# Routing of a mixture layer: the block table is made directly behind the block counts

**Trace summary.** How to read it: one execution, slowest core, us unless ns; L and a number is a source line. 1 busy time by engine, 2 the same in 40 slices (tenths; PEclk the granted TensorE clock), 3 DMA queues, 4 the chain that set the end, 5 groups by cost and what they waited for, 6 DMA issues and landing times.

```text
span 1359.4 us, 24531 instructions
## 1 busy us (share of the span) xinstructions
PE 1217.6 (90%) x7584; PEld 1062.1 (78%) x7584; DVE 761.6 (56%) x1101; ACT 675.0 (50%) x1071; POOL 332.7 (24%) x477
## 2 busy tenths in 40 slices
PE   7974999999789999999989999998999589999980
PEld 7974887878687997878778888887999578888860
DVE  6556676658254332322278888886413667676552
ACT  4332676657363322221267777775203247766652
POOL 4002365445321210000000010010001035555442
PEclk8997999999899999999999999999999799999995
DMA  8435999898562534545664445441503289999857
GB/s 296 163 120 201 304 338 332 241 305 268 124 229 62 168 104 130 156 126 154 172 195 136 132 132 143 126 125 56 189 8 159 92 322 302 332 327 292 267 152 264
DMA packets 101050, 263.21 MB, mean 194 GB/s; under 512 B 17475, under 2 KB 37579, under 8 KB 100944
## 3 DMA queue, kind: packets, MB, share of 16 engines
q1 hardware_dynamic: 84128, 211.06, 45.8%
q0 software_dynamic: 16672, 50.37, 15.4%
q10 hardware_dynamic: 144, 0.52, 0.1%
HBM read 262.40 MB, written 71.83 MB: 246 GB/s over the span
## 4 chain that ended last, share of the span: by engine, by line
PE 78%; issue 6%; DVE 5%; ACT 4%; DMA 3%; SPq 2%; POOL 1%; DVEq 0%; POOLq 0%; ACTq 0%
PE ps L421 19%; PE ps L423 18%; PE ps L422 18%; PE ps L1625 6%; PE ps L1895 4%; PE ps L1911 2%; PE ps L1882 2%; PE ps L1912 2%; PE ps L1883 2%; PE ps L1641 2%; PE ps L1771 1%; PE ps L1920 1%; SPq L694 1%; DMA h<-h_d 1%; DMA xg<-xn_d,idx_now 1%
## 5 line engine op out<-in xcount | busy, mean ns | idle before, releaser
L398 DVE TENSOR_TENSOR w_lo<-raw,w_hi 128x2048 fp32r<-128x2048 f32 x67 | 152.9, 2290 | 52.7 <-ACT w_hi L395 50.2
L421 PE MATMUL ps<-w_hi,xT_hi 128*128 128x512 f32 x368 | 151.5, 412 | 13.2 <-DVE w_lo L398 6.8
L423 PE MATMUL ps<-w_hi,xT_lo 128*128 128x512 f32 x368 | 145.7, 396 | 0.0
L422 PE MATMUL ps<-w_lo,xT_hi 128*128 128x512 f32 x368 | 144.3, 392 | 0.0
L395 ACT ACTIVATE w_hi<-raw 128x2048 fp32r<-128x2048 f32 x63 | 120.4, 1913 | 27.4 <-PE ps L423 26.8
L887 POOL TENSOR_TENSOR o_tok<-o_pair 128x256 f32<-128x256 f32 x32 | 23.6, 736 | 418.8 <-DVE o_pair L1550 418.8
L1123 ACT ACTIVATE group_hi<-ps 128x512 fp32r<-128x512 f32 (+2 forms) x192 | 87.6, 491 | 59.2 <-PE ps L1895 54.0
L1535 DVE TENSOR_REDUCE neg_max<-ps 128x1 f32<-128x1024 f32 (+7 forms) x128 | 96.6, 755 | 36.0 <-PE ps L1884 23.5
L1543 DVE TENSOR_TENSOR group_lo<-ps,group_hi 128x512 fp32r<-128x512 f32 (+2 forms) x192 | 100.4, 551 | 16.7 <-ACT group_hi L1123 15.2
L421 PE MATMUL ps<-hT_hi,w_hi 128*128 128x512 f32 x256 | 100.2, 392 | 2.2 <-issue 2.2
L423 PE MATMUL ps<-hT_hi,w_lo 128*128 128x512 f32 x256 | 99.7, 389 | 0.0
(11 more groups left out here) (271 smaller groups left out, 3318.7 us busy)
## 6 DMA issues: line engine op xcount, KB each, us to landing
raw<-in_w_gate SPq DMA_DIRECT2D x72, 512.0 KB
raw<-in_w_up SPq DMA_DIRECT2D x72, 512.0 KB
raw<-in_w_down SPq DMA_DIRECT2D x72, 512.0 KB
raw_third<-in_w_gate SPq DMA_DIRECT2D x32, 512.0 KB
raw_third<-in_w_up SPq DMA_DIRECT2D x32, 512.0 KB
raw_third<-in_w_down SPq DMA_DIRECT2D x32, 512.0 KB
h<-h_d SPq DMA_DIRECT2D x24, 512.0 KB, 4.6
xn_d<-xn SPq DMA_DIRECT2D x16, 512.0 KB, 2.7
```

Of the source, the lines that this page charges most:

```text
L398: dve.tensor_tensor(w_lo[:, s, :], src, w_hi[:, s, :].bitcast(F32), ALU.subtract).then_inc(lo_done[s], 1)
L421: pe.matmul(o, a_hi, b_hi, start=first, stop=False)
L422: pe.matmul(o, a_hi, b_lo, start=False, stop=False)
L423: return pe.matmul(o, a_lo, b_hi, start=False, stop=last)
```

**Old kernel.**

| | us |
|---|---|
| time, median of 3 | 1363.41 |
| the profiled execution, its time | 1361.21 |
| its span | 1359.4 |
| TensorE busy / VectorE busy | 1217.6 / 761.6 |
| mean granted TensorE clock | 0.96 of full |
| layer 0: first gather issued / first gate matmul | 111.96 / 121.34 |
| layer 1: first gather issued / first gate matmul | 1085.32 / 1094.88 |
| layer 0: second gather issued / its rows turned | 119.19 / 129.31 |
| layer 1: second gather issued / its rows turned | 1092.48 / 1101.12 |
| layer 0: first weight load of block 1 issued | 117.53 |

**Reference program.**

```python
g_idx = jnp.argmax(g_logits, axis=-1)
e_sel = jnp.take_along_axis(e_logits, g_idx[:, None, None], axis=1)[:, 0]
top_v, top_i = lax.top_k(e_sel, TOP_K)
top_w = jax.nn.softmax(top_v, axis=-1) * g_w
expert_id = g_idx[:, None] * EXPERTS_PER_GROUP + top_i
gates = jnp.sum(jax.nn.one_hot(expert_id, N_EXPERTS, dtype=jnp.float32) * top_w[..., None], axis=1)
hg = jnp.einsum('nd,edf->nef', t, w_gate)
hu = jnp.einsum('nd,edf->nef', t, w_up)
h = jax.nn.silu(hg) * hu * gates[:, :, None].astype(hu.dtype)
y = h.reshape(N, N_EXPERTS * D_EXPERT) @ w_down.reshape(N_EXPERTS * D_EXPERT, D)
```

**Patch.** VectorE makes the block table (and its `end` scan) right behind the block counts, the positions and `part`, in front of `blk_of`, `tok_of` and `slot_of`. SyncE waits for the token list before it issues block 2's weights. The operations themselves are the same.

```diff
         for b in range(1, 3):
+            if b == 2:
+                sp.wait_ge(tok_done, L + 1)
             load_block(b, (b, 0))
...
         do(dve.tensor_copy(m["part"][:, :, :], m["part_i"][:, :, :]))
+        do(dve.tensor_tensor_scan(m["end"][:, :], m["nb"][:, 1:1 + NE], m["zero"][:, :], 0.0, ALU.add, ALU.add))
+        cmp2 = m["cmp"][:, :].rearrange("p (b e) -> p b e", e=NE)
+        do(dve.tensor_tensor(cmp2, bc(iota_p[:, 0:NB].unsqueeze(2), [P, NB, NE]),
+                             bc(m["end"][:, :].unsqueeze(1), [P, NB, NE]), ALU.is_ge))
+        do(dve.tensor_reduce(m["tab"][:, 1, :], cmp2, AX.X, ALU.add))
+        do(dve.tensor_scalar(m["tab"][:, 0, :], m["tab"][:, 1, :], float(NE - 1), None, ALU.min))
...
+        dve.tensor_tensor(m["tab_i"][:, 0, :], m["of_i"][:, 0, :], m["of_i"][:, 1, :], ALU.add).then_inc(eid_done, 1)
+
         for t in range(2):
             dve.wait_ge(h_moved[t], 32 + 48 * L)
         do(dve.tensor_tensor(m["blk_of"][:, :, :], bc(iota_p[:, 0:NB].unsqueeze(1), [P, 2 * T, NB]),
...
-        do(dve.tensor_tensor_scan(m["end"][:, :], m["nb"][:, 1:1 + NE], m["zero"][:, :], 0.0, ALU.add, ALU.add))
         dve.wait_ge(tok_ps, L + 1)
         do(dve.tensor_copy(m["tok"][:, :], ps[:, 6, 256:256 + NB]))
         dve.scalar_tensor_tensor(out=m["tok_i"][:, :], in0=m["tok"][:, :], scalar=float(S),
                                  in1=ps[:, 6, 256 + NB:256 + 2 * NB], op0=ALU.add, op1=ALU.add).then_inc(tok_done, 1)
-        cmp2 = m["cmp"][:, :].rearrange("p (b e) -> p b e", e=NE)
...
-        dve.tensor_tensor(m["tab_i"][:, 0, :], m["of_i"][:, 0, :], m["of_i"][:, 1, :], ALU.add).then_inc(eid_done, 1)
```

More of the change, by code:

```diff
@@ L1261, in dve_moe @@
         do(dve.tensor_copy(m["part"][:, :, :], m["part_i"][:, :, :]))
[L1262 to L1271, removed]
         do(dve.tensor_tensor_scan(m["end"][:, :], m["nb"][:, 1:1 + NE], m["zero"][:, :], 0.0, ALU.add, ALU.add))
[L1274 to L1277, removed]
         cmp2 = m["cmp"][:, :].rearrange("p (b e) -> p b e", e=NE)
@@ L1296, in dve_moe @@
         dve.tensor_tensor(m["tab_i"][:, 0, :], m["of_i"][:, 0, :], m["of_i"][:, 1, :], ALU.add).then_inc(eid_done, 1)
+        for t in range(2):
+            dve.wait_ge(h_moved[t], 32 + 48 * L)
+        do(dve.tensor_tensor(m["blk_of"][:, :, :], bc(iota_p[:, 0:NB].unsqueeze(1), [P, 2 * T, NB]),
+                             bc(m["part"][:, 1, :].unsqueeze(2), [P, 2 * T, NB]), ALU.is_equal))
+        for j in range(2):
+            js = slice(j * T, (j + 1) * T)
+            dve.tensor_tensor(m["tok_of"][:, js, :, :], bc(m["blk_of"][:, js, :].unsqueeze(2), [P, T, 2, NB]),
+                              bc(tok_part[:, :, :].unsqueeze(3), [P, T, 2, NB]), ALU.mult)
+            dve.tensor_tensor(m["slot_of"][:, js, :], bc(iota_p[:, :].unsqueeze(1), [P, T, P]),
+                              bc(m["part"][:, 0, js].unsqueeze(2), [P, T, P]), ALU.is_equal).then_inc(slots_done, 1)
+        dve.wait_ge(tok_ps, L + 1)
+        do(dve.tensor_copy(m["tok"][:, :], ps[:, 6, 256:256 + NB]))
+        dve.scalar_tensor_tensor(out=m["tok_i"][:, :], in0=m["tok"][:, :], scalar=float(S),
+                                 in1=ps[:, 6, 256 + NB:256 + 2 * NB], op0=ALU.add, op1=ALU.add).then_inc(tok_done, 1)
         do(dve.tensor_reduce(m["m1"][:, :], es, AX.X, ALU.max))
```

**Forecast.** TensorE was taken to bound the kernel once a mixture layer runs. Floor 5.8 us, plus 2 and 1 for loads among gathers, minus 1 for earlier loads: 7.8, about 8 us; forecast 1371.5 us, range 1366 to 1378.

**After the run.** The kernel now needs 0.79% more time.

| | before | after |
|---|---|---|
| time, median of 12 runs, us | 1363.71 (1359.56 to 1366.98) | 1375.47 (1368.41 to 1381.22) |
| ratio | | 1.0079, 95% interval 1.0061 to 1.0096 |
| the profiled execution, its time | 1361.21 | 1380.93 |
| its span | 1359.4 | 1379.2 |
| mean granted TensorE clock of it | 0.960 | 0.944 |

The kernel became 11.8 us slower by the medians. The profiled execution after is 5.5 us slower than the median of its kernel and the one before 2.5 us faster than the median of its own, so their spans must not simply be subtracted: 19.8 us lie between them, and a part of that belongs to the single executions.

The account below looks back on a forecast made before the run.

Parts of the forecast that it names:

- a delay in the preamble has nothing behind it to vanish in: Preamble of both layers: TensorE has no weights' work while awaiting the first gathered tokens, so delay costs fully, 5.8 us together.
- a floor: Layer 0's preamble: first gate matmul at least 3.0 us later, from 4.0 us later tokens less 1.1 us given back.
- the opposite case: Layer 0: loads, not the first gather, set the start; kernel ends at 1363 us, no slower; within 0.5% had chance 0.40.
- The contention term: Layer 0: block 1's weights, started before the first gather, slow it by up to 5.3 us; 2 us taken.
- Layer 1's gate: Layer 1's preamble, same form as layer 0's: first gate matmul comes about 2.8 us later.
- The 1 us for block 2's load in front of the second gather: Layer 1: block 2's load now starts just behind the first gather and ahead of the second, costing 1 us.
- Loads begun earlier take 1 us out of the blocks after: Blocks after the start: loads begun earlier may remove 1 us of waiting, counted against the loss.

**Why the prediction was right and where it was not.**

**The direction was right and the time lies in the range; the way layer 0 loses its time was not as forecast, and a part of the agreement is luck.** Forecast were 1371.5 us, about 8 us more, range 1366 to 1378, slower by over 0.5% the likeliest; measured are 1375.5 us, 11.8 us more by the medians, and a ratio of +0.79%.

**The main cause of the slowdown, as measured:** the token list comes 3.9 us later in both layers, because 4.0 us of table operations now stand in front of it, and in layer 0 block 1's weights, started 3.6 us ahead of the first gather, stretch that gather from 4.7 to 8.1 us. Layer 0 ends 4.0 us later for both together, and layer 1 runs 4.2 us late, 1.3 of them through matmuls at the lower clock: 8.2 of the 11.8 us. With the change in layer 0 alone the kernel took 1368.3 us, in layer 1 alone 1364.4 (ratios +0.37% and +0.24%, the second with an interval of 0.03% to 0.45%); with the change whole but the early weights held back, 1368.9, and layer 0 then ended where it did before (273.8 us behind the scan that makes `cum`, an instruction just ahead of the change).

**The step "a delay in the preamble has nothing behind it to vanish in" failed for layer 0.** The prediction took 3.0 us of late gate matmul in layer 0 as a floor. The gate was that late (2.8 and 2.9 us in two kernels with the early weights held), but the layer's end moved by only 0.0 and 0.7 us: before the change TensorE waited 1.6 us for the second gather anyway, and all of block 1's first 12 matmuls ran at the lower clock, against 8 and 11 in those two. Both were spent already, and a late gate just used them. The prediction had the row that says so: the second gather's 10.07 us lay in the chain of waits. It used that row for the opposite case only, in which the loads set the start and the kernel ends at 1363 us. That case described layer 0 for a delay of 3 us, and not for the 7.2 us that came.

**The contention term was mis-sized.** What block 1's early weights cost the first gather was put at 2 us in layer 0 out of at most 5.3. Measured: 3.4 us on the first gather (8.1 against 4.7), with TensorE's turn of the rows 0.8 us slower besides, as its clock was at the lower level. The gate so came 4.4 us later than with the weights held (27.4 against 23.0 us behind `cum`). As the late tokens had already used what could absorb a delay, nearly all of it reached the end of the layer: 4.0 us. That the forecast for layer 0, 3.0 + 2 = 5 us, or 4 with the 1 us that it took off for earlier loads, came near 4.0 is luck: the contention was 2.4 us larger than forecast, and 3.2 of the gate's 7.2 us were absorbed where nothing was to be. Alone, early weights cost that layer 0.5 us and late tokens 0.0 to 0.7 us. The DMA side is as the Trainium skill has it, in "DMA: Bandwidth & Descriptors", section "Queues, rings and completion order": each DMA engine takes turns between the queues that it has work for, a packet at a time. This trace agrees with that: the gather went through GpSimd's queue, the weights through SyncE's, and while the gather took 8.1 us the DMA engines were busy at a share of 0.99.

**Layer 1's gate was right.** Forecast 2.8 us late, measured 2.9. No second gather was waited for there, before or after, so nothing hid the delay. The 1 us for block 2's load in front of the second gather did not appear: its rows were turned without a wait. In its place block 1's first seven matmuls ran at the lower clock, 1.3 us. That 2.8 + 1 = 3.8 lies near the measured 4.2 is luck in that part.

**"Loads begun earlier take 1 us out of the blocks after" did not happen.** The first output was 4.4 us late in layer 0 and 4.3 in layer 1, the twenty-second 4.8 and 4.2. In layer 0 block 1's weights had not been waited for before the change (ScalarE took them right behind its work on block 1's tokens), so loading them earlier had nothing to win.

**What the prediction left out is the clock, and a part of it stays open.** 3.6 of the 11.8 us (11.8 - 8.2) are in neither stage. In the profiled execution 11.6 us lie in stretches whose instructions the change doesn't touch, 8.0 of them behind the start of the attention, where the granted clock was 0.55 over 10 us in which it was 1.00 before. Most of these 8.0 us are not the change's: from the first transposes behind the attention to the second layer's `cum` it took 140.6 us after, 133.5 before, 140.5 in a kernel with the old order whose block 1 weights alone were early, and 133.5 in a kernel that holds the whole change. Such dips come in some executions of several of these kernels: the one with layer 1 alone ran from 1361.4 to 1374.9 us at mean clocks of 0.960 to 0.946, and the kernel before from 1359.0 to 1369.4 at 0.959 to 0.951. The fastest execution after, 1368.4, lies 8.8 us above the fastest before, 1359.6: close to the 8.2. So the medians probably hold more dips after than before; whether a later start of the stages makes them more frequent, or the draws did, no experiment here decides. With the gap in the preamble filled with idle transposes the kernel took 1373.8 us: in layer 0 that did raise the clock ahead of the gate, and neither gate came earlier.

**What to carry to other kernels.**

When two results are needed by different engines, make first the one on which the next transfer hangs: the old order hid 4.0 us of table behind the gather that the token list had released, and the new one hid nothing in return. Before starting a large load early, look at whether it is waited for at all, and which small transfer starts behind it: here the load had not been waited for, and the gather behind it took 8.1 us instead of 4.7. And a delay in front of a stage must be held against the second wait of that stage, not only the first: up to the slack of the next wait it costs little, and most of what goes beyond it stays, so two changes that each cost a layer under 1 us alone can cost 4 us together.

**What was not expected of the hardware.**

The first 16 transposes behind the attention, in the timeline before and then after:

```profile
940.98 2.06 PE L1625 MATMUL ps<-ident,o_tok 128*128 128x128 f32 x16 [2.00 <-POOLq L439]
```

```profile
949.54 3.68 PE L1628 MATMUL ps<-ident,o_tok 128*128 128x128 f32 x16 [2.00 <-POOLq L439]
```

Behind the same idle time of 2.0 us the same instructions took 2.06 us at 2.4 GHz in one trace and 3.68 us, mostly at 1.2 GHz, in the other. The kernel that holds the whole change and fills the gap in the preamble had 2.0 us of idle time there too, and a clock of 1.00 in the window. Executions of one kernel differ by more than 5 us in whole: with layer 0 changed and block 1's weights held, three runs took 1362.6 to 1363.5 us and four 1368.8 to 1370.4. A median of few runs can therefore miss a loss of 4 us that the stages of one trace show plainly, and such stages should be measured from an instruction just ahead of the change.
